# Decay levels of an HGRN mixer as products of forget gates, doubled block by block in place of scans and exponentials

## The edit

The levels are built from products. `span[l]` holds for each aligned block of 2^l tokens the product of its gates; `widen` makes it from `span[l-1]`. `q_dec` starts as q times its own gate; at each level the upper half of every block of `q_dec` is multiplied by the product of the lower half's gates, and the lower half of every block of k by that of the upper half's, both in place. The order becomes levels from fine to wide, then the cross block, then the state, one product after each of the tiles 0 to 9.

```diff
-HG_STEP = (0, 1, 2, 3, 5, 6, 8, 9, 10, 11)
-HG_LEVEL = (None, 8, 7, 0, 1, 2, 3, 4, 5, 6)
+HG_STEP = tuple(range(10))
+HG_CROSS, HG_STATE = 8, 9
...
-        lev = [part(ring, scratch + 2048 * j, 2048) for j in range(2)]
+        q_dec = part(ring, scratch, 8, NP_)
+        span = [hf[:, :, 0:NP_]]
+        for l in range(1, 8):
+            span.append(part(ring, scratch + 4096 - (4096 >> l), 8, NP_ >> l))
...  ScalarE
-            act.wait_ge(f_ok, 8)
-            A.activation(hf[:, :, 0:NP_], hf[:, :, 0:NP_], ACT.Ln).then_inc(logf_ok, 1)
-            def exponential(p):
-
-                act.wait_ge(lev_sub, p)
-                A.activation(lev[p % 2], lev[p % 2], ACT.Exp).then_inc(lev_exp, 1)
...
-            exponential(1)
-            exponential(2)
...
-                for p in products_after(t + 1):
-                    if p >= 3:
-                        exponential(p)
-                if t >= HG_STEP[9]:
+                if kind == "hg":
                     freed(act, (kind, i))
                     A.activation(hgt[:, i, :], hgt[:, i, :], ACT.Silu).then_inc(hgate_ok, 1)
...  VectorE
-                i = V.tensor_tensor_scan(bcum[:, h, :], cc("reset"), hf[:, h, 0:NP_], 0.0, ALU.mult, ALU.add)
+            def decayed_q(h):
+
+                dve.wait_ge(q_ok, h + 1)
+                i = V.tensor_tensor(q_dec[:, h, :], hq[:, h, 0:NP_], span[0][:, h, :], ALU.mult)
+                if h == HH - 1:
+                    i.then_inc(lev_x, 1)
+
+            def halves(x, m):
+                return x.rearrange("p h (n t) -> p h n t", t=2 * m)
+
+            def widen(l):
+
+                x = halves(span[l - 1], 1)
+                i = V.tensor_tensor(span[l], x[:, :, :, 0], x[:, :, :, 1], ALU.mult)
+                link(i)
...
             def operands(p):
 
+                l = p - 2
+                m = 1 << l
+                filled(dve, ("lv", p - 1, 3) if p <= HG_CROSS else ("cr", 1))
+                n = NP_ // (2 * m)
+                f = halves(span[l], 1)
+                if p < HG_CROSS:
+                    x = halves(q_dec, m)[:, :, :, m:]
+                    V.tensor_tensor(x, x, f[:, :, :, 0:1].to_broadcast([P, 8, n, m]), ALU.mult)
+                elif p == HG_CROSS:
+                    x = q_dec[:, :, P + m:P + 2 * m]
+                    V.tensor_tensor(x, x, f[:, :, 1, 0:1].to_broadcast([P, 8, m]), ALU.mult)
+                x = halves(hk[:, :, 0:NP_], m)[:, :, :, 0:m]
+                V.tensor_tensor(x, x, f[:, :, :, 1:2].to_broadcast([P, 8, n, m]), ALU.mult).then_inc(lev_x, 1)
...
             for h in range(HH):
                 scaled(hq[:, h, :], ("hq", h))
                 ahead(("hq", h))
-                if h < 4:
-                    running_sums(2 * h)
-                    running_sums(2 * h + 1)
-                if h == 3:
-                    sums()
-                if h == 5:
-                    exponents(1)
-            exponents(2)
-            operands(1)
-            dve.wait_ge(q_ok, 8)
+                if h < 7:
+                    widen(h + 1)
+                if h:
+                    decayed_q(h - 1)
+            decayed_q(HH - 1)
             for t in range(16):
                 for p in products_after(t - 1):
-                    if p == 0 or 3 <= p <= 6:
-                        choose(max(p - 2, 0))
-                for p in products_after(t + 1):
-                    if p >= 3:
-                        exponents(p)
+                    if 1 <= p <= HG_CROSS:
+                        operands(p + 1)
+                    if p <= 4:
+                        choose(p)
...
-                for p in products_after(t + 1):
-                    if p >= 3:
-                        operands(p)
...  TensorE
-                            if p:
-                                x, y = L[:, h, P * z:P * z + P], L[:, h, P * z:P * z + P]
-                            else:
-                                x, y = hk[:, h, P * z:P * z + P], hq[:, h, P * z:P * z + P]
-                            i = mm(bank(name)[:, P * a:P * a + P], x, y)
+                            y = q_dec[:, h, P * z:P * z + P] if p else hq[:, h, P * z:P * z + P]
+                            i = mm(bank(name)[:, P * a:P * a + P], hk[:, h, P * z:P * z + P], y)
```

More of the change, by code:

```diff
@@ L30 @@
 YROWS = -(-(ROUNDS * NE + 2) * C // P) * P
-CHUNK = 64
 NEPS, GEPS = 1e-6, 1e-5
@@ L62 @@
                ("cos", NT), ("sin", NT), ("dmask", RH * 256), ("dout", 2 * RH), ("osel", NS), ("room", 96), ("ones", P), ("col_gn", 64), ("col_hg", 64), ("hsel", NS), ("work", 4 * NT),
-               ("ltri", P), ("slot", C), ("exp8", 8), ("valid", 3), ("reset", NP_), ("lvl", 7 * P), ("place", 1)):
+               ("ltri", P), ("slot", C), ("exp8", 8), ("valid", 3), ("row_room", NP_), ("lvl", 7 * P), ("place", 1)):
     CONST[_n] = (_at, _at + _w)
@@ L117, in constants @@
     put("valid", va)
-    put("reset", np.broadcast_to((np.arange(NP_) % CHUNK != 0), (P, NP_)).astype(f))
     lv = np.zeros((P, 7, P), f)
@@ L263, in fills @@
         for p in products_after(t):
-            for j in range(2 if p == 2 else 4):
-                add(((("kt", j) if p == 1 else ("cr", j) if p == 2 else ("lv", max(p - 2, 0), j)), 4 + j))
+            for j in range(2 if p == HG_CROSS else 4):
+                add(((("kt", j) if p == HG_STATE else ("cr", j) if p == HG_CROSS else ("lv", p, j)), 4 + j))
         if t == 12:
@@ L422, in hybrid_step @@
         hf = part(arena, 2112, 8, NT)
-        att = part(arena, 2112, 8, 2, P)
-        hsq = part(arena, 2112, 8, NT)
         hk = part(arena, 4224, 8, NT)
         hgt = part(arena, 6336, 8, NT)
-        bcum = part(arena, 8448, 8, NP_)
+        att = part(arena, 8448, 8, 2, P)
         i_tok = part(arena, 10496, 2, D)
@@ L445, in hybrid_step @@
         fsmp = part(small, 64, 8, 8)
-        rest = part(small, 128, 8, 4)
-        near = part(small, 64 + 64 + 32, 8, 4)
         w_rt = part(small, 160, 8, 8)
@@ L570, in hybrid_step @@
         f_ok = sem("forget_ready")
-        logf_ok = sem("logf_ready")
-        lev_sub = sem("level_exponents")
-        lev_exp = sem("level_exp")
         lev_x = sem("level_operands")
@@ L927, in _ @@
                                ins["norm_ffn_g"][1][256 * c:256 * c + 256].partition_broadcast(32)).then_inc(rows_in, 16)
-            pool.wait_ge(lev_sub, 9)
             filled(pool, ("ho", 3))
@@ L1136, in _ @@
                 A.activation(hf[:, h, :], hf[:, h, :], ACT.Sigmoid).then_inc(f_sig, 1)
-            act.wait_ge(f_ok, 8)
-            A.activation(hf[:, :, 0:NP_], hf[:, :, 0:NP_], ACT.Ln).then_inc(logf_ok, 1)
-            def exponential(p):
-                act.wait_ge(lev_sub, p)
-                A.activation(lev[p % 2], lev[p % 2], ACT.Exp).then_inc(lev_exp, 1)
             def take(p):
-                if p == 1:
+                if p == HG_STATE:
                     act.wait_ge(zero_stored, 16 * ZERO_PARTS)
@@ L1151, in take @@
                                      bank(("kt", j)).rearrange("p (a t) -> p a t", a=4)), ("kt", j))
-                if p == 2:
+                if p == HG_CROSS:
                     for j in range(2):
@@ L1156, in take @@
                                      bank(("cr", j)).rearrange("p (a t) -> p a t", a=4)), ("cr", j))
-                if p >= 7:
-                    l = p - 2
-                    m = 1 << (l - 1)
+                if 5 <= p < HG_CROSS:
+                    m = 1 << (p - 1)
                     freed(act, ("lv", 4, 3))
                     for j in range(4):
-                        filled(act, ("lv", l, j))
+                        filled(act, ("lv", p, j))
                         for z in range(0, P, 2 * m):
                             i = A.copy(att[z:z + m, 2 * j:2 * j + 2, :, z + m:z + 2 * m].rearrange("p h a t -> p (h a) t"),
-                                       bank(("lv", l, j))[z:z + m, :].rearrange("p (a t) -> p a t", a=4)
+                                       bank(("lv", p, j))[z:z + m, :].rearrange("p (a t) -> p a t", a=4)
                                        [:, :, z + m:z + 2 * m])
-                        frees(i, ("lv", l, j))
+                        frees(i, ("lv", p, j))
             for h in range(HH):
@@ L1205, in _ @@
                     d.then_inc(hu_decayed, 1)
[L1206 to L1209, removed]
                 if t == 12:
@@ L1628, in _ @@
             forget(HH - 1)
[L1630 to L1642, removed]
@@ L1644, in running_sums @@
-            def running_sums(h):
-                dve.wait_ge(logf_ok, 1)
-                i = V.tensor_tensor_scan(bcum[:, h, :], cc("reset"), hf[:, h, 0:NP_], 0.0, ALU.mult, ALU.add)
-                if h == HH - 1:
-                    link(i)
-            def exponents(p):
-                l = HG_LEVEL[p]
-                if p >= 3:
[L1655 to L1674, removed]
-                else:
-                    i = V.tensor_tensor(lc, spread(rest), bch, ALU.subtract)
-                i.then_inc(lev_sub, 1)
@@ L1679, in operands @@
```

(54 more changed lines are left out.)

## The program it belongs to

```python
q, f, i, g = jnp.split(proj, 4, axis=-1)
q = silu(q)
forget = lb + (1.0 - lb) * sigmoid(f)
k = 1.0 - forget
logf = log(forget)
# S_t = diag(f_t) S_{t-1} + k_t i_t^T,  o_t = S_t^T q_t, in chunks of 64:
b = jnp.cumsum(gc, axis=1)
w = exp(where(tri, b[:, :, None] - b[:, None, :], -inf))
a = einsum('bthd,btshd->bhts', qc, w * kc[:, None])
o = einsum('bhts,bshe->bthe', a, ic) + einsum('bthd,bhde->bthe', qc * exp(b), s)
s_new = s * exp(b_last)[..., None] + einsum('bshd,bshe->bhde', kc * exp(b_last[:, None] - b), ic)
```

## Baseline

| | us |
|---|---|
| median of 3 executions | 1599.2 (1598.85 to 1600.02) |
| profiled execution, its own time | 1599.68 |
| its span in the profile | 1597.9 |
| PE busy (L1984 and others) | 1555.8 (97%) |
| DVE busy | 671.5 (42%) |
| ACT busy | 430.3 (27%) |

### One profiled run, no edit

One profiled execution on the slowest core, in us unless ns is written; L12 is line 12 of the kernel. 1 busy time (PEld: TensorE's weight loads), 2 busy tenths in 40 slices (PEclk: granted clock), 3 DMA queues, 4 the chain that ended last, 5 costly groups with the idle time before them and its releaser, 6 DMA issues.

```text
span 1597.9 us, 32512 instructions
## 1 busy us (share of the span) xinstructions
PE 1555.8 (97%) x14507; PEld 927.0 (58%) x14507; DVE 671.5 (42%) x1032; ACT 430.3 (27%) x626; POOL 87.6 (5%) x117
## 2 busy tenths in 40 slices
PE   7999999999999998999999999999999999999997
PEld 7887878999999987883333333333333333333332
DVE  6566867676655899542221201201312012013124
ACT  4444655544455675640000010010000000100001
POOL 1122221000000011001000000000000000000001
PEclk9999999999999999999999999999999999999999
DMA  9586775678755544469999999999999999999992
GB/s 354 205 292 256 263 268 177 211 244 275 240 181 195 188 169 160 170 260 365 429 424 401 427 419 401 425 394 430 421 403 427 413 404 425 413 416 414 396 429 108
DMA packets 135691, 514.97 MB, mean 322 GB/s; under 512 B 6460, under 2 KB 57860, under 8 KB 127236
## 3 DMA queue, kind: packets, MB, share of 16 engines
q1 hardware_dynamic: 115092, 447.93, 71.3%
q0 software_dynamic: 15968, 57.97, 9.9%
q10 hardware_dynamic: 4496, 7.02, 1.2%
HBM read 472.43 MB, written 40.47 MB: 321 GB/s over the span
## 4 chain that ended last, share of the span: by engine, by line
PE 85%; DVE 8%; ACT 2%; issue 1%; ACTq 0%; DVEq 0%
PE ps L1984 84%; DVE ring_low_parts L1378 1%; DVE ring L1427 1%; ACT ring_low_parts L992 1%; PE ps L2132 1%; DVE ring L1717 1%; DVE arena L1707 1%; DVE ring L1690 0%; DVE ring L1689 0%; ACT ring L1142 0%; DVE ring L1667 0%; DVE arena L1373 0%; DVE arena L1647 0%; DVE expert_arena L1951 0%; DVE expert_arena L1941 0%
## 5 line engine op out<-in xcount | busy, mean ns | idle before, releaser
L1984 PE MATMUL ps<-ring,expert_x_turned 128*32 128x448 f32 x5376 | 508.1, 539 | 0.2 <-DVE expert_x_turned L1868 0.2
L1984 PEld LDWEIGHTS ps<-ring,expert_x_turned 128*32 128x32 f32 x5376 | 175.1, 110 | 330.4 <-issue 330.3
L1984 PE MATMUL ps<-normed_high,ring_low_parts 128*128 128x264 f32 x1344 | 271.7, 293 | 3.7 <-ACT ring_low_parts L992 2.5
L1984 PE MATMUL ps<-ring,expert_hidden_turned 128*32 128x512 f32 x2496 | 269.3, 592 | 0.0
L1378 DVE TENSOR_TENSOR ring_low_parts<-ring,ring_low_parts 128x1024 fp32r<-128x1024 f32 (+3 forms) x184 | 209.3, 1143 | 92.3 <-ACT ring_low_parts L992 92.0
L992 ACT CAST ring_low_parts<-ring 128x1024 fp32r<-128x1024 f32 (+3 forms) x184 | 180.6, 983 | 220.0 <-PE ps L1984 215.9
L1912 DVE TENSOR_TENSOR expert_arena<-expert_arena,ps 128x1344 f32<-128x1344 f32 x16 | 24.9, 1554 | 500.7 <-PE ps L1984 500.7
L1984 PEld LDWEIGHTS ps<-normed_high,ring_low_parts 128*128 128x128 f32 x1344 | 219.9, 192 | 7.9 <-issue 6.2
L1984 PEld LDWEIGHTS ps<-ring,expert_hidden_turned 128*32 128x32 f32 x2496 | 81.2, 110 | 185.7 <-issue 185.7
L1984 PE MATMUL ps<-normed_low,ring_low_parts 128*128 128x264 f32 x640 | 163.6, 290 | 0.0
L1984 PE MATMUL ps<-h_parts,ring_low_parts 128*128 128x264 f32 x1056 | 129.9, 285 | 0.0
(11 more groups left out here) (288 smaller groups left out, 1215.5 us busy)
## 6 DMA issues: line engine op xcount, KB each, us to landing
ring<-in_moe_w_gate SPq DMA_DIRECT2D x64, 1792.0 KB, 13.6
ring<-in_moe_w_down SPq DMA_DIRECT2D x48, 2048.0 KB, 16.4
ring<-in_moe_w_up SPq DMA_DIRECT2D x48, 1792.0 KB, 14.8
expert_piece_slot<-in_moe_w_up SPq DMA_DIRECT2D x16, 1792.0 KB, 15.3
ring<-in_ret_w_in SPq DMA_DIRECT2D x8, 2048.0 KB, 10.1
ring<-in_state_retention POOLq DMA_DIRECT2D x32, 512.0 KB, 6.7
out_ret_s<-ring POOLq DMA_DIRECT2D x32, 512.0 KB, 3.4
ring<-in_hg_w_in SPq DMA_DIRECT2D x8, 2048.0 KB, 7.7
```

The source lines that it names most:

```text
L1984: return nc.tensor.matmul(out, lhsT, rhs, start=first, stop=last)
```

## Expected

TensorE was taken as the floor, waiting for VectorE between 560 and 660 us. A ceiling of 12.4 us less 5.5 (3.5 idle, 2 semaphores) gave a gain of about 6.9 us: 1592.5 us, within 1588.5 to 1597.0.

## Timing with the edit

Faster: a run takes 0.84% less time than it did.

The changed kernel takes 1586.6 us (median of 4, 1586.39 to 1587.16) against 1599.6 us (median of 4, 1598.85 to 1602.43) for the kernel before: ratio 0.9916, 95% interval 0.9905 to 0.9928, 13 us faster. The prediction said 1592.5 us, and 1588.5 to 1597.0.

What follows compares the result with a forecast made beforehand.

Steps and rivals of the forecast that it cites:

- TensorE is the floor: Whole step; between 560 and 660 us TensorE waits for VectorE, busy 89.1 of 100 us, so 10.9 us idle.
- the removed subtractions: VectorE, two subtractions of 1.2 us per level: six full levels save 14.7 us, the wide ones some 4 more.
- The ceiling: 560 to 660 us: at most 12.4 us to gain, 10.9 of TensorE idle time and about 1.5 of clock.
- Five tiles with a selection: Products 0 to 4, one per tile: VectorE 9.2 us against TensorE's about 8.5, leaving about 3.5 us of idle.
- The in-place chain: Product, operands, product in the HGRN levels: semaphores cost perhaps 2 us of the ceiling.
- at worst 1606 us: Operands late behind sample state: eight steps expose 2.4 us each, 19.6 in all, 7 us more; no separate chance.

## Afterwards

### Why the prediction was right in direction and wrong in size

The main cause of the 13 us is that VectorE's queue in the HGRN attention is shorter. In the stage from the first HGRN projection to the matmuls that form the new state it is busy 104.8 us instead of 127.4, and TensorE, which had stood idle for 10.9 us there, does so for 1.1. With two 1.13 us subtractions for each of seven products put back on VectorE, and nothing else, the time went from 1586.6 to 1597.1 us; with one it was 1590.9.

- *TensorE is the floor and waits for VectorE there; the removed subtractions are what counts.* Right, by the two runs above. From the second tile on VectorE's busy time fell by 19.2 us (81.35 to 62.16), and the prediction had counted 18.7. Giving ScalarE its Exp back with the round trip cost only 2.4 us, and the old spacing of the products 2.5; before the change VectorE had waited for an Exp for 1.0 us in all.
- *The ceiling is 12.4 us, 10.9 of idle time and 1.5 of clock* (0.04 of 40 us is 1.6). Too low: the stage became 13.5 us shorter. From the second tile to the matmuls that form the new state TensorE's idle time went from 10.9 to 1.1 us, 9.7 us less. Its busy time fell by 3.6 us (82.13 to 78.54) with the same 936 matmuls, so that 14.5 us were there to be had. 1.7 of that is clock: two stretches of 4 us stood at 0.73 and 0.84 of full speed before and none does after. The other 1.9 us is what is left over, by subtraction; gaps that the modelled ends of matmuls cover would look like this, which no run here isolates. The Trainium skill, Perfetto Trace Analysis, Identifying the Most-Contended Engine, calls matmul busy time no good measure of how close TensorE is to its limit (roofline), because pipelined instructions look smaller in the trace. Here too the busy time was no fixed measure of the work, 3.6 us less for the same matmuls; that pipelining is the reason for any of it, no run shows.
- *Five tiles with a selection keep VectorE 9.2 us against TensorE's 8.5 and leave 3.5 us of idle; with 2 more for semaphores, 5.5 us do not come back.* This is the step that failed: VectorE's work in a tile was sized too large, and idle time followed from it that did not come. Four tiles carry all that work, not five: the tile of the first product has no sample state and no operands made in place. These four take 8.30 to 8.41 us each on TensorE, which is busy throughout (33.35 of 33.35 us), and VectorE needs 8.33. The prediction added mean durations, 1.22 us for a multiplication and four times 0.73 for a selection. But an instruction of VectorE starts before the recorded end of the one before it: multiplications start 1.13 apart and four selections take 2.45 from start to start of the next work. Summed by starts the tile is 1.13 + 1.14 (operands) + 2.45 (selections) + 0.33 (scaling) + 1.14 (low part) + 0.07 + 2.07 (sample state) = 8.33 us, against 9.2. The distances of operands and selections could be read in the trace of the kernel before, in order of time (1.14 and 2.45 us). The Trainium skill, Vector Engine (DVE) Microarchitecture Reference, section 5.2 Measured stream behaviour, states, for streams of 32-bit integers, 1.04 ns per column and about 75 ns per instruction after queue overlap. By it 1024 columns would take an estimated 1.14 us; the measured 1.13, with fp32, agrees.
- *The in-place chain costs 2 us in semaphores, and at worst 1606 us if VectorE reaches operands late.* Neither came, and the 2 us had been put in without a row of the trace. VectorE makes the operands of the next product while TensorE projects: in one tile it began them 0.5 us behind the end of the product (578.41 against 577.89), and their 2.3 us fit into the 4.8 us of projection and spreads. In the whole stage waits for the in-place operands are 0.8 us.

The forecast gain was thus 12.4 less 5.5, 6.9 us; the 5.5 should have been about 1, and the 12.4 about 14.5, which gives 13.4 for this part of the kernel against the 13.0 measured for the whole. So both terms erred to the same side. (1599.2 less 6.9 is 1592.3; the forecast said 1592.5.)

The tie also says what the gain hangs on. With 8.31 against 8.33 us per tile, what VectorE is given in those tiles costs time: one subtraction more made its tile 9.58 us long, two 10.71. In the later tiles VectorE has room, and so 7.9 us of subtractions cost 4.3 us, and 15.8 us cost 10.5. Not settled: how the other 2.5 us or so, between the kernel with both subtractions back (1597.1) and the kernel before (1599.6), divide among Exp, order, spacing and the 6.3 us by which VectorE is still less busy than before (121.1 against 127.4). Taking the subtractions for the seven levels out of the kernel before, with each Exp left in place, gave only 6.7 us; its early operands for state and cross block still held the selection of the first product back by 2.1 us, and its stage is 2.9 us longer than that of the new kernel with one subtraction put back, though VectorE is as busy (112.9 and 113.1 us). The order of the products may be the reason; no run changed it alone. The one run meant to add Exp and spacing up (1606.6 us) issued its Exp too late and measured a stall of its own.

### What to carry to other kernels

When two engines run in lockstep, cost a stage by distances between starts in the order of time, for each engine, and not by mean durations: an error of 10% (9.2 us against 8.33) decides here between 3.5 us of idle time and almost none. When an engine's waits end on several different lines of another, suspect the other's whole queue, and test it by putting plain work into it: here each microsecond of VectorE's work cost 0.5 to 0.7 us of time. Operands made in place were no burden here, as they were made while their reader had other work.

### What the runs showed of the hardware

Apart from the run with Exp and old spacing together, whose waits were 2.5 to 4.8 us long, the granted clock of TensorE fell in this stage (in any of the eight traces) only where the product of 16-column matmuls was interrupted by waits. Before the change, around that product (629 to 631 us), and right behind it:

```profile
629.40:633.40 4.00, 3.41 (x137) 3.06 (x122) 4.00 (x6) 0.21 (x1) 0.54 (x1) 0.73 0.75 214
633.40:637.40 4.00, 3.46 (x25) 3.22 (x23) 3.49 (x4) 3.85 (x13) 0.00 (x0) 0.84 0.18 62
```

Fourteen matmuls of 264 columns then started 0.22 us apart instead of 0.12, the lower of the two levels (1.2 instead of 2.4 GHz). With one or two subtractions put back the clock fell at the same product, to 0.61 over 4 us (1.0 to 1.3 us of waiting ahead of it, two waits of 0.23 us between its parts; before the change 1.53 us, and 0.22 and 0.23). In the kernel after, the same 128 instructions ran through in 1.28 us and the clock stayed at 1.00. It stayed there too in the kernel before without its subtractions, with no wait ahead of the product and one of 0.19 us inside. Where the clock fell before the change, it cost about 1.7 us more than the waits themselves, an estimate from the two granted clocks (0.27 and 0.16 of 4 us). That the waits made it fall is read from their standing together, and no run varied them alone.
